# Sums of squares and the spread of their roots with rounded operands, and a reordered end of the first stage

### What is the reference?

```python
p = jnp.einsum('btd,dc->btc', h, w_in).astype(F32)
qkv, z, b_a, a_a, ... = split_cols(p)
conv = cw[0] * xc[:, 0:T]                      # 4 taps along the tokens
...
qkv = jax.nn.silu(conv)
q_a, k_a, v_a = jnp.split(qkv, [H_A * DK_A, 2 * H_A * DK_A], axis=-1)
q_a = l2norm(q_a.reshape(B, T, H_A, DK_A)) * (DK_A ** -0.5)
k_a = l2norm(k_a.reshape(B, T, H_A, DK_A))

def l2norm(x):
    return x * lax.rsqrt(jnp.sum(x * x, axis=-1, keepdims=True) + EPS)
```

### What was edited?

The squares are split into a rounded high part and a rounded low part on GpSimd, and TensorE adds both with two rounded matmuls. The row selector is a strip of 48 columns with a one in two places, so that every sum stands in rows 0 to 15 and again in rows 32 to 47. ScalarE takes the roots of all 48 rows and rounds them; VectorE puts what the rounding left off into rows 32 to 47, and the spread matrix has a one in both places, so that one rounded matmul spreads the sum of both parts. GpSimd builds that matrix with one addition, and ScalarE no longer waits for it. The convolution of the last block moves ahead of the first three norms on VectorE, and the last value heads are woven with norms 3 to 5; keys are turned from spread 6 on, and not from spread 4 on.

```diff
+    SQL, SQH = k.carve_r(13528, 2 * NT, 2, NT), k.carve_r(19840, 2 * NT, 2, NT)
-    ROW = k.carve(24496, 256, 16, 16)
-    SPREAD = k.carve(21376, 2048, 16, 128)
-    RS = k.carve(14136, NT)
+    STRIP, ROW = k.carve(24496, 64), k.carve_r(24496, 64)
+    SPREAD = k.carve_r(21376, 2048, 16, 128)
+    RS, RSP = k.carve(14136, NT), k.carve_r(13528, NT)
...
@@ gpsimd
-        link(nc.gpsimd.memset(ROW[:, :, :], 1.0))
-        keep(ROW, [[1, 16], [-1, 16]], 0, 0)
-        keep(ROW, [[-1, 16], [1, 16]], 0, 0)
+        link(nc.gpsimd.memset(STRIP, 0.0))
+        nc.gpsimd.memset(STRIP[:, 15:16], 1.0)
+        link(nc.gpsimd.memset(STRIP[:, 47:48], 1.0))
+        pl.drain()
+        link(nc.gpsimd.tensor_copy(ROW, STRIP))
...
+            if 3 <= b < 19:
+                i = b - 3
+                pl.wait_ge(s["sq_ready"], i + 1)
+                if i >= 2:
+                    pl.wait_ge(s["ssum_done"], i - 1)
+                nc.gpsimd.tensor_copy(SQH[:, i % 2, :], SQ[:, i % 2, :]).then_inc(s["sqh_ready"], 1)
+                pl.wait_ge(s["sqh_ready"], i + 1)
+                nc.gpsimd.tensor_tensor(SQL[:, i % 2, :], SQ[:, i % 2, :], SQH[:, i % 2, :], ALU.subtract).then_inc(s["sql_ready"], 1)
             if b == 19:
                 pl.wait_ge(unit_done, 20)
-                nc.gpsimd.memset(RS[:, :], 0.0)
-                link(nc.gpsimd.memset(SPREAD[:, :, :], 1.0))
-                keep(SPREAD, [[-1, 16], [0, 128]], 0, 1)
-                keep(SPREAD, [[1, 16], [0, 128]], 0, -1)
-                pl.drain().then_inc(s["spread_ready"], 1)
+                nc.gpsimd.tensor_tensor(SPREAD[0:48, :, :], bc_last(ident[0:48, 0:16], 128), bc_last(ident[0:48, 32:48], 128),
+                                        ALU.add).then_inc(s["spread_ready"], 1)
@@ scalar
             if b == 20:
                 act.wait_ge(s["ssum_done"], 16)
-                act.wait_ge(s["spread_ready"], 1)
-                link(nc.scalar.activation(RS[0:16, :], psum[3][0:16, 0:NT], ACT.Ln, bias=epsc[0:16, :]))
-                nc.scalar.activation(RS[0:16, :], RS[0:16, :], ACT.Exp, scale=-0.5).then_inc(s["rs_ready"], 1)
+                link(nc.scalar.activation(RS[0:48, :], psum[3][0:48, 0:NT], ACT.Ln, bias=epsc[0:48, :]))
+                nc.scalar.activation(RS[0:48, :], RS[0:48, :], ACT.Exp, scale=-0.5).then_inc(s["rs_ready"], 1)
+                act.wait_ge(s["rs_ready"], 1)
+                nc.scalar.activation(RSP[0:48, :], RS[0:48, :], ACT.Copy).then_inc(s["rsh_ready"], 1)
@@ vector
         for b in range(NCB):
-            if b == 23:
-                for i in range(3):
-                    norm(i)
+            if b == 22:
+                dve.wait_ge(s["rsh_ready"], 1)
+                nc.vector.tensor_tensor(RSP[32:48, :], RS[32:48, :], RSP[32:48, :], ALU.subtract).then_inc(s["rsl_ready"], 1)
             dve.wait_ge(s["hist_ready"], b + 1)
...
+            if b == 23:
+                for i in range(3):
+                    norm(i)
             if b >= 19:
                 vturn(b - 19)
-        for h in range(NCB - 19, 8):
-            vturn(h)
-        for i in range(3, 16):
+        vturn(5)
+        norm(3)
+        norm(4)
+        vturn(6)
+        norm(5)
+        vturn(7)
+        for i in range(6, 16):
             norm(i)
@@ tensor
-            pe.wait_ge(s["sq_ready"], i + 1)
-            mm(psum[3][0:16, 0:NT], ROW[:, i, :], SQ[:, i % 2, :], start=(i == 0), stop=(i == 15)).then_inc(s["ssum_done"], 1)
+            pe.wait_ge(s["sql_ready"], i + 1)
+            row = ROW[:, 15 - i:63 - i]
+            mm(psum[3][0:48, 0:NT], row, SQH[:, i % 2, :], start=(i == 0), stop=False)
+            mm(psum[3][0:48, 0:NT], row, SQL[:, i % 2, :], start=False, stop=(i == 15)).then_inc(s["ssum_done"], 1)
...
-            mm(psum[i % 3][:, 0:NT], SPREAD[:, KEYS_FIRST[i][1], :], RS, start=True, stop=True).then_inc(s["rb_done"], 1)
+            mm(psum[i % 3][:, 0:NT], SPREAD[0:48, KEYS_FIRST[i][1], :], RSP[0:48, :], start=True, stop=True).then_inc(s["rb_done"], 1)
         pe.wait_ge(s["spread_ready"], 1)
-        pe.wait_ge(s["rs_ready"], 1)
+        pe.wait_ge(s["rsl_ready"], 1)
         for i in range(3):
             spread(i)
-        for h in range(NCB - 19, 8):
-            turn_v(h)
-        for i in range(3, 16):
+        turn_v(5)
+        spread(3)
+        spread(4)
+        turn_v(6)
+        spread(5)
+        turn_v(7)
+        for i in range(6, 16):
             spread(i)
-            if i in (6, 8, 10):
-                turn_last(i // 2)
-            if i == 4:
+            if i in (8, 10, 12):
+                turn_last(i // 2 - 1)
+            if i == 6:
                 pe.wait_ge(s["vT_evac"], 8)
-            if 4 <= i < 12:
-                turn_k(i - 4)
+            if 6 <= i < 14:
+                turn_k(i - 6)
```

More of the change, by code:

```diff
@@ L344, in front @@
         wsh_ready ws_ready small_done smT_ready small_ready
-        hist_done hist_ready conv_ready conv_silu last_ready last_done last_evac sq_ready ssum_done rs_ready rb_done
+        hist_done hist_ready conv_ready conv_silu last_ready last_done last_evac sq_ready sqh_ready sql_ready ssum_done rs_ready rsh_ready rsl_ready rb_done
         qk_ready vT_done vT_evac kT_done kT_evac par_done par_ready g_ready gsum_done gsum_ready lr_done lr_ready
```

### Where does the old version spend its time?

One profiled execution on the slowest core, in us unless ns is written; L12 is line 12 of the kernel. 1 busy time (PEld: TensorE's weight loads), 2 busy tenths in 40 slices (PEclk: granted clock), 3 DMA queues, 4 the chain that ended last, 5 costly groups with the idle time before them and its releaser, 6 DMA issues. The chain is left out here.

```text
span 896.9 us, 16046 instructions
## 1 busy us (share of the span) xinstructions
PE 832.8 (93%) x6718; PEld 688.4 (77%) x6718; DVE 403.7 (45%) x692; ACT 311.3 (35%) x614; POOL 214.4 (24%) x245
## 2 busy tenths in 40 slices
PE   7999988998899989989899999997999999999895
PEld 6988877998786969856689999997996565565451
DVE  4688884444532634154586331663152222223223
ACT  5586545324124336333174444323311000110013
POOL 8611124748230211101243005657000000000001
PEclk8899999999978789999889999999999999999998
DMA  7934103300000478610595454444297999999992
GB/s 209 306 129 141 49 1 106 99 1 1 1 2 6 124 232 296 197 32 12 200 272 168 142 176 153 147 151 172 96 422 315 423 420 421 420 421 420 421 405 94
DMA packets 100801, 174.99 MB, mean 195 GB/s; under 512 B 10449, under 2 KB 85809, under 8 KB 88899
## 3 DMA queue, kind: packets, MB, share of 16 engines
q1 hardware_dynamic: 100726, 173.92, 53.8%
HBM read 162.63 MB, written 10.95 MB: 194 GB/s over the span
## 5 line engine op out<-in xcount | busy, mean ns | idle before, releaser
L286 PE MATMUL ps<-rounded,rounded 128*128 128x304 f32 x632 | 198.6, 314 | 6.7 <-PEq L1336 4.2
L288 PE MATMUL ps<-rounded,rounded 128*128 128x304 f32 x632 | 193.9, 307 | 0.0
L287 PE MATMUL ps<-hL,rounded 128*128 128x304 f32 x504 | 155.2, 308 | 0.0
L286 PEld LDWEIGHTS ps<-rounded,rounded 128*128 128x128 f32 x632 | 122.1, 193 | 19.6 <-issue 15.4
L288 PEld LDWEIGHTS ps<-rounded,rounded 128*128 128x128 f32 x632 | 122.1, 193 | 0.0
L274 POOL TENSOR_TENSOR rounded<-ring,rounded 128x2048 fp32r<-128x2048 f32 x16 | 73.4, 4586 | 192.1 <-ACT rounded L268 136.7
L274 DVE TENSOR_TENSOR rounded<-ring,rounded 128x2048 fp32r<-128x2048 f32 x32 | 74.7, 2335 | 58.6 <-ACT rounded L268 58.3
L268 ACT ACTIVATE rounded<-ring 128x2048 fp32r<-128x2048 f32 x48 | 91.6, 1910 | 21.1 <-PE ps L288 16.2
L287 PEld LDWEIGHTS ps<-hL,rounded 128*128 128x128 f32 x504 | 98.3, 195 | 0.1
L1146 PE MATMUL ps<-arena 128*128 128x128 f32 (+1 forms) x576 | 64.7, 277 | 1.6 <-DVE arena L1051 1.1
L2195 POOL TENSOR_SCALAR arena<-arena,plain 128x512 f32<-128x512 f32 x2 | 3.1, 1564 | 260.9 <-ACT plain L2265 260.9
(11 more groups left out here) (416 smaller groups left out, 1562.1 us busy)
## 6 DMA issues: line engine op xcount, KB each, us to landing
ring<-in_w_in SPq DMA_DIRECT2D x36, 1024.0 KB, 7.0
ring<-in_expert_w_gate SPq DMA_DIRECT2D x19, 1024.0 KB, 19.6
arena<-in_expert_w_up SPq DMA_DIRECT2D x16, 1024.0 KB, 22.1
arena<-in_expert_w_down SPq DMA_DIRECT2D x14, 1024.0 KB, 20.2
ring<-in_expert_w_up SPq DMA_DIRECT2D x13, 1024.0 KB, 21.4
ring<-in_expert_w_down SPq DMA_DIRECT2D x10, 1024.0 KB, 22.3
arena<-in_expert_w_gate SPq DMA_DIRECT2D x10, 1024.0 KB, 21.6
ring<-in_w_proj_a SPq DMA_DIRECT2D x4, 1024.0 KB, 5.1
```

Source lines behind the costliest of these rows:

```text
L286: self.nc.tensor.matmul(self.psum[b][:, 0:NT], h[:, j, c], xh(j), start=(j == 0), stop=False)
L287: self.nc.tensor.matmul(self.psum[b][:, 0:NT], h[:, j, c], xl(j), start=False, stop=False)
L288: ins = self.nc.tensor.matmul(self.psum[b][:, 0:NT], lo[:, j, c], xh(j), start=False, stop=(j == KB - 1))
```

### What were the times without the change?

| what | value |
|---|---|
| time, median of 3 runs (lowest, highest) | 895.01 us (894.86, 897.22) |
| time of the profiled execution | 898.77 us |
| its span | 896.9 us |
| TensorE busy | 832.8 us (93%) |
| VectorE, ScalarE, GpSimd busy | 403.7, 311.3, 214.4 us |
| mean granted TensorE clock | 0.953 |
| line 759, sum of squares | 32 records of 424 ns, from 45.6 to 110.1 us |
| line 815, spread of the roots | 32 records of 419 ns, from 128.4 to 146.0 us |

### Faster or slower?

Run time went up by 0.75%.

The changed kernel takes 902.24 us (median of four runs, 901.44 to 902.83); the kernel before, on the same chip, 895.85 (894.86 to 897.22). The ratio is 1.0075 with a 95% interval from 1.0041 to 1.0109: it is slower, where 888 us was forecast. A ratio leaves out executions that took over 1.5% longer than the fastest of the same kernel.

A forecast was written before the change was run, and what follows sets the result against it. TensorE was taken to pace the projection blocks: 7.5 us saved on sums, less 1 for late GpSimd, plus 0.5 at most from norms and 0.5 from the mask, made the stage 7 us shorter: 888 us, between 884 and 892.

The forecast's parts named there:

- The chain of key and last-row evacuations at the end: End of the first stage: ScalarE's gapless evacuations, 2.12 us for two heads, start about as late and last as long.
- the way to the other side: GpSimd's two passes hold up every block and TensorE enters the next stage at its lower clock: about 898 us.
- The new order of norms, values and keys: Stage's end: the eighth value head leaves VectorE only behind six norms, so the evacuations start about as late as now.
- Rounded sums: Projection blocks: two rounded matmuls at 0.28 us replace a sum of about 0.75, saving 0.47 a block, 7.5 over sixteen.
- a GpSimd that is late at times: Projection blocks: rounding and subtraction take 1.7 to 2.5 us, late behind long ScalarE turns; 1 us taken off in all.
- What was saved would reach the stage's end: The first stage gets 7 us shorter, and what follows starts behind a barrier and moves with it: 888 us.
- The half microsecond for the mask ahead of the roots: Stage's end: ScalarE no longer waits for the spread mask ahead of the roots, worth another 0.5 us.

### Why was the prediction wrong?

The forecast was 888 us from a first stage that is 7 us shorter, with 4 chances in 100 for slower. The kernel took 902.24 us against 895.85.

**Main cause: the spreads were cut to 48 rows, and TensorE's clock stayed at 1.2 GHz to the end of the stage and into the next.** With the spreads put back on 128 rows, the added ones zero in the spread matrix, the change took 895.55 us (ratio to before 1.0007, 0.9975 to 1.0039) and not 902.24; with the plain spreads of the old kernel cut to 16 rows and nothing else changed, the old kernel took 912.11 us (ratio 1.0242, 1.0154 to 1.0330). In the changed kernel the granted clock is 0.50 from 134 to 152 us; in the old one it is 1.00 from 140 us on. From the last sum of squares to the end of the stage it took 43.9 us in place of 37.6, and the next stage's first four groups of matmuls 6.49 us in place of 3.97. This is why the change is slower; that it would not have been faster even so, with 895.55 us, has a second cause, the saving on the sums, below.

Taking the forecast point by point:

- *The chain of key and last-row evacuations at the end "starts about as late as now, relative to the last block, and lasts as long".* The first half was right: it starts 9.7 us behind the last block's matmuls, before 9.4. The second half is the step that turned the sign. It lasted 13.4 us (135.29 to 148.66) in place of 8.5 (137.16 to 145.70), since TensorE, at half its clock, needed 3.55 us for two heads' transposes, spreads and last rows, and became the bound. The forecast had priced every row at the clock of the old trace, and had treated the spread's long fp32 passes as plain cost. They were what the clock had come back beside: the old trace has it at 0.79 from 134 to 140 us and at 1.00 behind that. It was their rows that counted and not their length: the same long passes over 16 rows left it at 0.50 from 128 us on.
- *The lower clock was named as the way to the other side, at about 898 us, but as an accident at the border of the next stage, and together with a GpSimd that holds up every block.* The low clock was the outcome, for another reason, and it covers the stage's end too. The Trainium skill, in "TensorE: Matmul & The Clock Gate", Part 1, puts the clock down to how busy the engine has lately been. The runs here agree only in part. In the old kernel the clock fell at the end of a wait of 3.00 us, and with the new order alone it kept 1.00 through waits of 1.41 and 0.96 us; but with every spread of the changed kernel issued four times TensorE was busy for all of 128 to 152 us, and the clock still fell to 0.50 and stayed there (910.65 us). The measurement decides: whether the clock came back was told by the rows of the spreads, not by the time for which the engine was busy. The wait of the old kernel:

```profile
133.43 1.51 PE L700 MATMUL ps<-masks,arena 128*128 128x128 f32 x6 [3.00 <-DVE arena L654]
```

- *The new order of norms, values and keys costs nothing.* Right. In the old kernel alone it left the time as it was (ratio 1.0003, 0.9969 to 1.0037) and made the way from the last sum to the stage's end 0.8 us shorter; taken out of the changed kernel it left that way at 43.8 us.
- *Rounded sums save 0.47 us a block, 7.5 us over sixteen, as VectorE and the others have room, less 1 us for a GpSimd that is late at times.* This term was 2.5 to 3 times too large: from the first sum to the last it takes 61.6 us and not 64.2, a gain of 2.6. The price of the matmuls was about right (TensorE's busy time in that stretch falls by 6.4 us), the room was not. Before, VectorE was busy for 52.04 of that stretch's 64.20 us:

```profile
45.60:109.80 64.20, 64.20 (x409) 54.09 (x408) 52.04 (x86) 42.69 (x114) 8.11 (x32) 1.00 0.34 107
```

After, for 56.89 of 61.60, and TensorE has gaps:

```profile
44.80:106.40 61.60, 57.78 (x408) 55.58 (x409) 56.89 (x80) 40.72 (x113) 38.39 (x60) 1.00 0.33 104
```

The added busy time is not added work: beside GpSimd's new instructions VectorE's old ones take longer. Three taps of a convolution in the timeline before:

```profile
72.23 1.75 DVE L675 SCALAR_TENSOR_TENSOR arena<-arena,small 128x328 f32<-128x328 f32 x3
```

And after, with GpSimd's rounding and subtraction at the same time, and a copy of three columns that took 2.25 us behind VectorE's weight subtraction (0.19 us in the median before):

```profile
67.15 2.91 DVE L274 TENSOR_TENSOR rounded<-ring,rounded 128x2048 fp32r<-128x2048 f32 x1
67.86 2.25 POOL L469 COPY arena<-arena 128x3 f32<-128x3 f32 x1
...
73.12 0.43 POOL L477 CAST rounded<-arena 128x304 fp32r<-128x304 f32 x1
73.15 2.41 DVE L684 SCALAR_TENSOR_TENSOR arena<-arena,small 128x328 f32<-128x328 f32 x3
...
73.64 0.97 POOL L479 TENSOR_TENSOR rounded<-arena,rounded 128x304 fp32r<-128x304 f32 x1
```

The line of the taps is 675 in the old kernel and 684 in the new one. Where GpSimd has nothing to do, the new kernel's taps take the old time:

```profile
114.42 1.75 DVE L684 SCALAR_TENSOR_TENSOR arena<-arena,small 128x328 f32<-128x328 f32 x3
```

Beside GpSimd the taps go from 1.75 to 2.41 us, and TensorE waits 5.8 us in seven places for the subtraction, by its row in the new trace. The Trainium skill, in "GPSIMD Engine Reference", Specifications, says that GpSimd shares its SBUF interfaces with VectorE and contends with VectorE instructions that have two SBUF inputs; the taps are such, and this trace agrees, with 0.66 us on three of them. The cause of this shortfall is read from the traces; no run took GpSimd's part away.

- *What was saved would reach the stage's end.* Of the 3.6 us that the last sum came earlier, 1.4 were gone before the last block: from the last sum to the last block's last matmul it takes 18.8 us in place of 17.4. VectorE, now the later of the two, hands out the first value head 10.3 us behind the last sum (before 8.7), and TensorE waits 2.7 us for it where it waited 0.9. In both kernels the building of the spread matrix on GpSimd holds up a convolution just there (three taps 5.14 us, before 5.02). The half microsecond for the mask ahead of the roots was not on the path: the first spread starts 0.9 us behind the last block's last matmul before and 1.0 after. So the change with 128-row spreads ends its stage only 1.3 us before the old kernel (146.4 against 147.7 us), and in all it is no faster.

### What carries over to other kernels?

A matmul that looks wasteful, with rows of zeros or too long, may be what TensorE's clock comes back beside: before a thin stretch of such matmuls is made shorter or narrower, read the granted clock there, and keep the operands at all 128 rows, even of zeros, as long as that costs no time. Price the end of a stage at both levels of the clock, for a chain that has ScalarE as its bound at 2.4 GHz can have TensorE as its bound at 1.2. Work that is moved to GpSimd beside a VectorE that is busy for four fifths of a stretch is paid for on VectorE too: look for the same VectorE instruction with and without GpSimd beside it, and price the stretch with the longer one.

### What did the runs show of the hardware that was not expected?

- Spreads over few rows did not bring the clock back, though TensorE was busy: 0.50 from 134 to 152 us, busy for the whole time, both with rounded spreads over 48 rows issued four times and with plain ones over 16. With 128 rows it came back, though rows 16 to 127 (plain) or 48 to 127 (rounded) of the spread matrix held only zeros; with the rounded ones it did so behind a stretch where TensorE was busy for 5.19 of 6 us.
- Waits of nearly the same length did not always have the same effect on the clock. At the same place, ahead of the first value head, the changed kernel kept 1.00 behind a wait of 2.71 us, and with the old order put back its clock fell behind one of 2.69 us (0.72 from 116 to 122 us).
- GpSimd and VectorE held each other up in both directions: three taps took 2.41 us in place of 1.75 beside two GpSimd instructions and 5.14 beside the building of the spread matrix (5.02 in the old kernel, which builds it too); a GpSimd copy of three columns took 2.25 us in place of 0.19.
- Code that was the same took different times behind the first stage. With the rounded sums alone the stage ended at the same 147.7 us as before, and the GLA stage 9.6 us later, with more of it at 1.2 GHz (0.83 against 0.94 from 400 to 450 us). Executions of the unchanged kernel spread from 889.8 to 900.7 us over these sessions. A difference of a few microseconds in this kernel therefore needs the stage's own trace beside the total.
